# Filling TensorE's gaps with idle matmuls, giving second slabs their own banks, and reordering the first slabs of each layer

## What was changed

- `pe_idle` issues matmuls of 384 columns whose result nobody reads. The mixer gets 10 before the latent queries, 6 after the preparations, 6 after the gate projection and 12 before the first gated chunk; the convolution gets 12 before its last taps and 20 before its output.
- `pe_first` replaces the paired projections of a layer's first slab: for each chunk it waits for the high part, does the two products with it for both column blocks, and only then waits for the low part.
- The second slab of each of these layers writes banks 2 and 3 (2 and 7 in the convolution's output) instead of 0 and 1. The second half of the HGRN values writes banks 6, 7, 2, 3.
- In the convolution the first taps come after the projection `ca` of chunk 2 instead of after `cb` of chunk 1. The output's second slab is split before the layer norm. ScalarE loads the table for Silu before it waits for the first chunk, and makes the high part before the copy that the low part needs.

```diff
--- before.py
+++ after.py
@@ -227,7 +227,7 @@
 
 
 def mix_steps():
-    prep = [[("rope",), ("lsq",)], [("lsum",)], [("lrs",)], [("q",)], [("kv",)], [("qe",)], [("kve",), ("kre",)], [("vml",)],
+    prep = [[("rope",), ("lsq",)], [("lsum",)], [("lrs",)], [("idle", 1, 5, 10)], [("q",)], [("kv",)], [("qe",)], [("kve",), ("kre",)], [("vml",)],
             [("vmle",), ("nsq", 0), ("nsq", 1), ("nsq", 2)], [("nsum", 0), ("nsum", 1), ("nsum", 2)], [("nrs",)],
             [("nsc",), ("ksq", 0), ("ksq", 1)], [("kk",), ("ksum", 0), ("ksum", 1), ("ksq", 2), ("ksq", 3)],
             [("ksum", 2), ("ksum", 3), ("qsq", 0), ("qsq", 1)], [("qsum", 0), ("qsum", 1), ("qsq", 2), ("qsq", 3)],
@@ -247,12 +247,13 @@
     J = behind(jobs(0, 32), *((22 + 4 * i, ("gsq", 2, i)) for i in range(4)))
     out = [x for turns in zip(chunk(0, 8), chunk(1, 8)) for t in turns for x in t]
     out += [x for t in chunk(2) for x in t]
-    out += interleave((prep, 18), (one, 28))
+    out += interleave((prep, 19), (one, 28))
+    out += [("idle", 2, 4, 6)]
     out += interleave((J[:16], 16), (two, 16))
     out += [("zeros",), ("bl", 0), ("bl", 1)]
     out += interleave((J[16:], 19), (three, 34))
-    out += [("w", 14, 0, 4), ("brs",)] + [("w", 14, q, 4) for q in range(1, 4)] + [("bre",)]
-    four = [[("kct",), ("tok", 14)], [("toke", 14), ("gt", 4)], [("csoft",), ("gte", 4)], [("gt", 5)],
+    out += [("w", 14, 0, 4), ("brs",)] + [("w", 14, q, 4) for q in range(1, 4)] + [("idle", 3, 4, 6), ("bre",)]
+    four = [[("kct",), ("tok", 14)], [("toke", 14), ("idle", 4, 1, 12), ("gt", 4)], [("csoft",), ("gte", 4)], [("gt", 5)],
             [("cl",), ("gte", 5)], [("gt", 6)], [("cexp",), ("gte", 6)], [("cw",), ("gt", 7)], [("gte", 7)], [("cT",)], [("cTe",)]]
     passes = [[("wo", c, q)] for c in range(8) for q in range(6)]
     passes = behind(passes, *((6 * c + 6, ("wor", c)) for c in range(7)))
@@ -329,6 +330,8 @@
 
 
 HGRN_STEPS = hgrn_steps()
+
+VALUE_BANKS = ((2, 3, 4, 5), (6, 7, 2, 3))
 
 
 RS = {n: i + 1 for i, n in enumerate((
@@ -536,6 +539,7 @@
     P.spent = {}
 
     P.early = {name: P.split_pos[P.index[slab]] + 1 for name, slab in FIRST.items()}
+    P.early["cout"] = P.split_pos[P.index["cout", 1]]
     P.cw1_spent = {}
     return P
 
@@ -659,10 +663,39 @@
         pass
 
 
-def pe_pair(a, b):
-
-    for _ in zip(a, b):
-        pass
+def pe_first(pe, P, name, slab, keys):
+
+
+    Z, PS = P.Z, P.PS
+    p = P.split_pos[P.index[slab]]
+    wh, wl = P.WH[p % NSPLIT], P.WL[p % NSPLIT]
+    out = []
+    for key in keys:
+        b, before = P.banks.claim_mm(key)
+        pe.wait_ge(Z.evac[b], before)
+        out.append(b)
+    pe.wait_ge(Z.wlo, p + 1)
+    for k in range(KC):
+        high, low = P.hh[:, k, :], P.hl[:, k, :]
+        pe.wait_ge(Z.hh, HH[name] + k + 1)
+        for m, b in enumerate(out):
+            c = slice(128 * m, 128 * m + 128)
+            pe.e.matmul(PS[b][:, :], wh[:, k, c], high, start=k == 0, stop=False)
+            pe.e.matmul(PS[b][:, :], wl[:, k, c], high, start=False, stop=False)
+        pe.wait_ge(Z.hl, HL[name] + k + 1)
+        for m, b in enumerate(out):
+            t = pe.e.matmul(PS[b][:, :], wh[:, k, 128 * m:128 * m + 128], low, start=False, stop=k == KC - 1)
+            if k == KC - 1:
+                t.then_inc(Z.full[b], 1)
+    P.spent[p] = P.banks.full(keys[1])
+
+
+def pe_idle(pe, P, key, b, n):
+
+    _, before = P.banks.claim(("idle", key), b, readers=0, told=False)
+    pe.wait_ge(P.Z.evac[b], before)
+    for _ in range(n):
+        pe.e.matmul(P.PS[b][:, 0:384], P.ones, P.con[:, :], start=True, stop=True)
 
 
 def pe_row_sum(pe, P, name):
@@ -675,11 +708,7 @@
     pe.wait_ge(Z.sq, 8 * n)
     pe.e.matmul(P.PS[b][:, :], P.ones, P.sq[1][:, :], start=False, stop=True).then_inc(Z.full[b], 1)
     if name in FIRST:
-
-        b, before = P.banks.claim(("idle", name), 7, readers=0, told=False)
-        pe.wait_ge(Z.evac[b], before)
-        for _ in range(6):
-            pe.e.matmul(P.PS[b][:, 0:384], P.ones, P.con[:, :], start=True, stop=True)
+        pe_idle(pe, P, name, 7, 6)
 
 
 def normed(P, name):
@@ -690,18 +719,21 @@
 def pe_out(pe, P, name, need):
     for c in range(8):
         if c == 0:
-            pe_pair(*(pe_project(pe, P, (name, m), (name, 0), m, need, parts=8) for m in range(2)))
+            pe_first(pe, P, name, (name, 0), [(name, m) for m in range(2)])
         elif c > 1:
-            pe_whole(pe, P, (name, c), (name, c // 2), c % 2, need)
+
+            pe_whole(pe, P, (name, c), (name, c // 2), c % 2, need, bank={2: 2, 3: 7}.get(c))
 
 
 def pe_ffn(pe, P, name):
     Z, F, f = P.Z, P.F[name], 32 * ("ffn", "m0", "m1").index(name)
-    pe_pair(*(pe_project(pe, P, (name, "up", m), (name + "1", 0), m, normed(P, name), parts=8) for m in range(2)))
+    pe_first(pe, P, name, (name + "1", 0), [(name, "up", m) for m in range(2)])
     for s in FFN_STEPS[1:]:
         for m in range(2):
             if s[0] == "up":
-                pe_whole(pe, P, (name, "up", 2 * s[1] + m), (name + "1", s[1]), m, normed(P, name))
+
+                pe_whole(pe, P, (name, "up", 2 * s[1] + m), (name + "1", s[1]), m, normed(P, name),
+                         bank=2 + m if s[1] == 1 else None)
             else:
                 g, q = s[1:]
                 pe_whole(pe, P, (name, "dn", g, 2 * q + m), (name + "2", 4 * g + q), m,
@@ -739,6 +771,8 @@
                 live[c] = pe_project(pe, P, ("w", c), ("win", PLACE[c] // 2), PLACE[c] % 2, normed(P, "mix"),
                                      M=12 if c == 14 else 128, parts=parts)
             next(live[c])
+        elif kind == "idle":
+            pe_idle(pe, P, *step[1:])
         elif kind == "lsum":
             o, _ = take("cq", 6, told=False)
             x = squares("cq0")
@@ -966,17 +1000,10 @@
         if last:
             t.then_inc(Z.full[b], 1)
 
-    pe_pair(*(pe_project(pe, P, (k, 0), ("cin", 0), m, normed(P, "conv"), parts=8) for m, k in enumerate(("ca", "cb"))))
-    for j in range(KC):
+    pe_first(pe, P, "conv", ("cin", 0), [("ca", 0), ("cb", 0)])
+    def taps(j):
         i = j % 2
-        if j < 7:
-            pe_whole(pe, P, ("ca", j + 1), ("cin", j + 1), 0, normed(P, "conv"))
-            if j == 6:
-                total("mean", 2, P.acc[:, :], (Z.ysum, 5), True, True)
-            pe_whole(pe, P, ("cb", j + 1), ("cin", j + 1), 1, normed(P, "conv"))
         b, before = banks.claim(("tap", j), 4 + i)
-        if j == 7:
-            total("dev", 6, C.y[:, 6, :], (Z.yc, 7), True, False)
         pe.wait_ge(Z.evac[b], before)
         pe.wait_ge(Z.u4[i], 256 * (j // 2 + 1))
         pe.wait_ge(Z.dg, j + 1)
@@ -986,9 +1013,24 @@
                 t = mm(PS[b][32 * g:32 * g + 32, :], C.w4[i][:, q, g, :], C.u4[i][:, g, 4 * q:4 * q + S], start=q == 0,
                        stop=q == n - 1)
         t.then_inc(Z.full[b], 1)
+
+    for j in range(KC):
+        if j < 7:
+            pe_whole(pe, P, ("ca", j + 1), ("cin", j + 1), 0, normed(P, "conv"), bank=2 if j == 0 else None)
+            if j == 1:
+                taps(0)
+            if j == 6:
+                total("mean", 2, P.acc[:, :], (Z.ysum, 5), True, True)
+            pe_whole(pe, P, ("cb", j + 1), ("cin", j + 1), 1, normed(P, "conv"), bank=3 if j == 0 else None)
+        if j == 7:
+            pe_idle(pe, P, "copies", 7, 12)
+            total("dev", 6, C.y[:, 6, :], (Z.yc, 7), True, False)
+        if j:
+            taps(j)
     total("var", 3, P.acc[:, :], (Z.vs, 6), True, False)
     total("dev", 6, C.y[:, 7, :], banks.evac(("tap", 7)), False, True)
     total("var", 3, C.sq[2][:, :], (Z.var_sq, 8), False, True)
+    pe_idle(pe, P, "variance", 7, 20)
     pe_out(pe, P, "cout", normed(P, "cout"))
 
 
@@ -1018,20 +1060,27 @@
             p = P.split_pos[P.index[("hin", 2 * x + half)]]
             wh, wl = (w[p % NSPLIT][:, :, :].rearrange("p (k two) c -> p k (two c)", two=2) for w in (P.WH, P.WL))
             if half == 0:
-                for j in range(4):
-                    _, before = banks.claim(("v", x, j), 2 + j)
-                    pe.wait_ge(Z.evac[2 + j], before)
+                for j, b in enumerate(VALUE_BANKS[x]):
+                    _, before = banks.claim(("v", x, j), b)
+                    pe.wait_ge(Z.evac[b], before)
             pe.wait_ge(Z.wlo, p + 1)
             for i, j in [(i, j) for i in range(4) for j in range(4)] if half == 0 else \
                     [(i, j) for j in range(4) for i in range(4)]:
-                k, tok = 4 * half + i, slice(128 * j, 128 * j + 128)
-                for w in normed(P, "hgrn")(k):
-                    pe.wait_ge(*w)
-                mm(PS[2 + j][:, :], P.hh[:, k, tok], wh[:, i, :], start=k == 0, stop=False)
-                mm(PS[2 + j][:, :], P.hl[:, k, tok], wh[:, i, :], start=False, stop=False)
-                t = mm(PS[2 + j][:, :], P.hh[:, k, tok], wl[:, i, :], start=False, stop=k == 7)
+                k, tok, b = 4 * half + i, slice(128 * j, 128 * j + 128), VALUE_BANKS[x][j]
```

(26 more changed lines are left out.)

## The program it belongs to

```python
def first_block(x, ...):
    h = rms_norm(x, norm1_w)
    cols = split_cols(h @ w_in, IN_SIZES)          # 1024 x 2700
    # four mixers of 4 heads / 256 channels each: short convolution, sparse attention (nsa),
    # latent attention (mla), stick breaking attention
    y = rms_norm(concat(y_a, y_b, y_c, y_d) per group of 256, out_norm_w)
    x = x + y @ w_out
    x = x + square(relu(rms_norm(x, norm2_w) @ ffn_w1)) @ ffn_w2       # 1024 -> 4096 -> 1024
    return x

def second_block(x, c, ...):
    cond = silu(c)
    for i in range(2):
        sh1, sc1, g1, sh2, sc2, g2 = split(cond @ ada_w[i] + ada_b[i])
        h = modulate(rms_norm(x, norm1_g[i]), sh1, sc1)
        y = conformer_conv(h, ...) if i == 0 else hgrn2_mixer(h, ...)
        x = x + g1 * y
        x = x + g2 * sq_relu_mlp(modulate(rms_norm(x, norm2_g[i]), sh2, sc2), w1[i], w2[i])
    return rms_norm(x, final_g)

def conformer_conv(h, w_in, dw_w, dw_b, ln_g, ln_b, w_out):
    a, gate = split(h @ w_in)                      # 1024 -> 2 x 1024
    u = a * sigmoid(gate)
    y = depthwise_conv(u, dw_w, 31 taps) + dw_b
    return silu(layer_norm(y, ln_g, ln_b)) @ w_out
```

## The kernel as it stood

| | |
|---|---|
| median of 3 runs | 2114.16 us (2113.67 to 2115.06) |
| profiled execution: time, span | 2114.9 us, 2113.1 us |
| TensorE busy | 2013.7 us, 95% of the span |
| VectorE busy | 1181.4 us, 56% |
| ScalarE busy | 780.1 us, 37% |
| granted TensorE clock, mean of the span | 0.977 |

### One profiled run, no edit

One profiled execution on the slowest core, in us unless ns is written; L12 is line 12 of the kernel. 1 busy time (PEld: TensorE's weight loads), 2 busy tenths in 40 slices (PEclk: granted clock), 3 DMA queues, 4 the chain that ended last, 5 costly groups with the idle time before them and its releaser, 6 DMA issues.

```text
span 2113.1 us, 22616 instructions
## 1 busy us (share of the span) xinstructions
PE 2013.7 (95%) x9086; PEld 1554.6 (74%) x9086; DVE 1181.4 (56%) x1851; ACT 780.1 (37%) x1063; POOL 0.2 (0%) x4
## 2 busy tenths in 40 slices
PE   5889989899999999979999999999999999999997
PEld 3467656678888866637888888787777777888886
DVE  4125555575656457865656654546777755343434
ACT  4564444442322341154322323433343544232232
POOL 0000000000000000000000000000000000000000
PEclk9899979999999999989999999999999999999999
DMA  6111221135445314422555452221111122222221
GB/s 232 48 40 61 89 90 41 47 143 204 186 188 199 140 63 133 134 79 70 199 192 202 172 215 96 90 79 60 60 60 40 60 100 80 100 89 91 101 79 40
DMA packets 41344, 232.09 MB, mean 110 GB/s; under 512 B 6100, under 2 KB 7028, under 8 KB 15512
## 3 DMA queue, kind: packets, MB, share of 16 engines
q1 hardware_dynamic: 40856, 230.09, 30.1%
q10 hardware_dynamic: 384, 0.55, 0.1%
HBM read 219.84 MB, written 2.11 MB: 105 GB/s over the span
## 4 chain that ended last, share of the span: by engine, by line
PE 87%; DVE 5%; ACT 5%; issue 2%; SPq 1%; DMA 0%; DVEq 0%; ACTq 0%
PE ps L646 23%; PE ps L648 22%; PE ps L647 22%; PE ps L1059 2%; PE ps L827 2%; PE ps L849 2%; PE ps L986 2%; ACT L135 1%; PE ps L1092 1%; PE ps L833 1%; PE ps L1080 1%; PE ps L1030 1%; PE ps L1032 1%; PE ps L1031 1%; PE ps L861 1%
## 5 line engine op out<-in xcount | busy, mean ns | idle before, releaser
L646 PE MATMUL ps<-hh,wh 128*128 128x512 f32 (+1 forms) x1458 | 597.4, 410 | 30.4 <-DVE hl L2191 8.4
L648 PE MATMUL ps<-hh,wl 128*128 128x512 f32 (+1 forms) x1458 | 573.6, 393 | 0.0
L647 PE MATMUL ps<-hl,wh 128*128 128x512 f32 (+1 forms) x1458 | 573.5, 393 | 0.0
L1739 DVE TENSOR_TENSOR wl<-raw,wh 128x2048 fp32r<-128x2048 f32 (+2 forms) x188 | 342.6, 1827 | 164.4 <-ACT wh L139 164.4
L139 ACT ACTIVATE wh<-raw 128x2048 fp32r<-128x2048 f32 (+2 forms) x168 | 284.5, 1697 | 328.6 <-PE ps L648 254.1
L646 PEld LDWEIGHTS ps<-hh,wh 128*128 128x128 f32 (+1 forms) x1458 | 276.6, 190 | 114.1 <-issue 42.8
L648 PEld LDWEIGHTS ps<-hh,wl 128*128 128x128 f32 (+1 forms) x1458 | 276.1, 189 | 60.4
L647 PEld LDWEIGHTS ps<-hl,wh 128*128 128x128 f32 (+1 forms) x1458 | 276.9, 190 | 54.9 <-issue 3.4
L1795 DVE SCALAR_TENSOR_TENSOR xT<-ps,mod,xT 128x512 f32<-128x512 f32 x80 | 59.7, 749 | 158.9 <-PE ps L648 158.5
L648 PE MATMUL ps<-ffnHh,wl 128*128 128x512 f32 x256 | 99.6, 389 | 0.0
L648 PE MATMUL ps<-m0Hh,wl 128*128 128x512 f32 x256 | 99.6, 389 | 0.0
(11 more groups left out here) (361 smaller groups left out, 2529.5 us busy)
## 6 DMA issues: line engine op xcount, KB each, us to landing
raw<-in_m SPq DMA_DIRECT2D x64, 1024.0 KB, 4.9
raw<-in_ada SPq DMA_DIRECT2D x48, 1024.0 KB, 4.8
raw<-in_ffn SPq DMA_DIRECT2D x32, 1024.0 KB, 6.9
raw<-in_hin SPq DMA_DIRECT2D x20, 1024.0 KB, 4.8
raw<-in_win SPq DMA_DIRECT2D x11, 1024.0 KB, 6.7
raw<-in_cin SPq DMA_DIRECT2D x8, 1024.0 KB, 4.9
cus<-cu SPq DMA_DIRECT2D x112, 66.0 KB, 2.0
xT<-in_xT SPq DMA_DIRECT2D x16, 256.0 KB, 4.6
```

The costliest lines, as they stand in the source:

```text
L646: pe.e.matmul(out, wh[:, k, c], xh(k), start=i == 0, stop=False)
L647: pe.e.matmul(out, wh[:, k, c], xl(k), start=False, stop=False)
L648: t = pe.e.matmul(out, wl[:, k, c], xh(k), start=False, stop=i == n - 1)
L1739: t = dve.e.tensor_tensor(P.WL[p % NSPLIT][:, k, :], P.raw[n % NRAW][:, k, :], P.WH[p % NSPLIT][:, k, :].bitcast(F32), ALU.subtract)
```

## Timing with the edit

The kernel needs nearly the same time, 0.46% less.

The changed kernel takes 2104.68 us (median of 5 runs, 2104.42 to 2105.86), the kernel before 2115.06 us in the same runs (2113.67 to 2115.61): ratio 0.9954, 95% interval 0.9942 to 0.9967, so 10.4 us or 0.5% faster. The forecast was 20 us. The profiled execution has a span of 2104.1 us at a mean granted clock of 0.989 (before 2113.1 us at 0.977).

The account below looks back on a forecast made before the run. TensorE, busy for 95% of the span, was taken as the bound, so only its gaps and clock could gain. 10 + 2.8 + 3.8 + 1.5 + 3 + 4.5 - 4 = 21.6 us, taken as 20: 2094 us, range 2083 to 2106.

Parts of the forecast that it names:

- First stretch of the mixer: Mixer, 56 to 100 us: low clock costs 10 us, idle matmuls overrun by 3 us, about 5 us won net.
- Second stretch: Mixer, 265 to 310 us: low clock costs 10 and 5 us, idle matmuls overrun by 6 us, 5 us won net.
- both falls come after TensorE stood idle: Mixer: the clock's falls in both low-clock stretches, costing 10 us and 10 plus 5 us, follow idle time of TensorE.
- Convolution's start: Convolution's first slabs and taps: own banks remove a 2.8 us wait, later first taps hide about 1.5 us of copies.
- Convolution's end: Last taps and output: 3.8 us bank wait removed; idle matmuls overrun by 8 us, net 4 us lost beyond that.
- First slabs: First slabs of five layers: taking high parts first wins about 0.9 us at each, 4.5 us in all.
- 3 us for own banks: Normalised layers other than the convolution: own banks save an estimated 3 us in all.
- Slower, 2123 us: Whole kernel: clock falls all the same, 66 idle matmuls add 20 us, gap savings return 11; chance of slower 0.05.

Follow-up runs that it names:

- run 18: Not a label of a run: part of "would have run 18 us at half clock", where 18 us is a duration.

## Review

### Why the prediction was wrong on the size and right on the direction

What made the kernel faster is the granted clock over one stretch of the mixer. Before, TensorE stood idle for 3.9 us ahead of the mixer's latent queries, and from 61 to 79 us it ran at the half level, 0.50: a 512-column fp32 matmul took about 1.0 us instead of 0.5. Ten idle matmuls in that gap keep the level at 1.00. Added alone to the kernel before they gave 2106.75 us against 2114.51 us, 7.8 of the 10.4 us; taken out of the changed kernel, with the order of everything else kept, they left it at 2114.06 us, no faster than before (ratio 0.9982, 0.9961 to 1.0004). The rest of the change, between the traces of the kernel with only the ten and the changed kernel, comes to 1.7 us: its gains of 6.4 us in the four feed-forward, MLP and HGRN layers are eaten by losses of 3.5 us in the mixer and 1.2 us in the convolution.

The Trainium skill (TensorE: Matmul & The Clock Gate, "What's actually happening") has just two levels, 1.2 and 2.4 GHz; the stretches here agree, with 0.50 and 1.00 and mixtures where a level ends inside one. Its section "HAM oscillation — how this bites in real kernels" prices low-clock time at half of it. An estimate by that is 9 us for the 18 us; the trace of the ten alone shows 7.4 us won at the gate projection.

In that trace the queries start at 65.3 us instead of 61.1 us, so a part of what the clock gave was paid back in idle matmuls and in a piece of projection that now stands ahead of the queries.

Point by point:

- *First stretch of the mixer, 10 us of low clock, net gain about 5 us.* Right: the gate projection came 5.3 us sooner in the changed kernel, 7.4 us with the ten alone. Six further idle matmuls behind the preparations lie between the two figures; they were not run apart, and traces of kernels with the same list up to this point differ by up to 1.7 us here.
- *Second stretch, net gain about 5 us.* Wrong in sign: the lead of 5.3 us at the gate projection was 2.9 us at the end of the mixer. The step that failed is "both falls come after TensorE stood idle", from which it followed that a filled gap would keep the clock. The overrun of the eighteen idle matmuls put there (six behind the gate projection, twelve ahead of the first gated chunk) was judged about right, 6 us (measured 5.7). But with the gap filled and TensorE shown busy without a break from 265 to 288 us, the clock fell at 287 us, in the middle of short attention matmuls, and 290 to 310 us stayed at 0.50. Without these eighteen matmuls the mixer ended 2.5 us sooner. That is not the forecast gain either: the half level then lasted from about 275 to 305 us.
- *Convolution's start: 2.8 us for the bank, 1.5 us for the copies and 0.9 us for the order of the parts won.* Wrong in sign: the stretch grew by 1.4 us. Both waits went, but the prediction read them as TensorE's alone and followed no one else. VectorE works in a fixed order: TensorE's taps added, its own taps, next slab, next gate. The later taps left it idle for 8.99 us, and TensorE then waited 1.8 us for a gated chunk and 1.5 us for its copies, both made late by that. A third wait, 2.9 us for a slab's low part, came because TensorE reached that slab while VectorE was still at its own taps. With the first taps put back, and the own banks kept, the stretch took 120.9 us instead of 124.1 us, so between these two traces the move cost 3.3 us and the rest of the change won 1.9 us. The stretch varies: it took 123.1 to 125.8 us in four traces with the late taps and 122.4 us in the other trace with them back, in which the clock fell during the first taps.
- *Convolution's end: 3.8 us won by the own bank and early split, 4 us lost to idle matmuls that overrun.* Right in sum (0.2 us lost by the forecast, 0.2 us won by the marks: +2.85 us ahead of the first sum of squares and -3.05 us behind it), but by luck, as two misses cancel. Without the twenty idle matmuls ahead of the output the stretch of layer norm and output was 4.15 us shorter, 55.1 us, though it then ran at the half level for some 4 us; before the change it was 62.3 us. So the rest of the change won 7.2 us there, not 3.8: besides the bank's 3.8 us the wait for the first part shrank from 8.4 to 6.2 us. And the idle matmuls lost up to 7.0 us, not 4. The twelve ahead of the last taps were not left out alone, so their 2.85 us are not shown to be theirs: 23.81 us became 26.66 or 26.67 us in every kernel that had them and was 23.86 us in the one with the ten alone, which also lacks the early split.
- *First slabs, 0.9 us each at five layers, and 3 us for own banks.* Right: first slabs start 0.8 us sooner behind the row sum (0.48 us of wait instead of 1.27 us), and bank waits of 1.3, 1.4 and 0.9 us are gone. The four layers beside the convolution won 3.2, 2.1, 1.2 and 0.9 us. The 3.2 us hold 1.1 us that are not the banks': the kernel with the ten alone won them too, since the fall at the end of the mixer that the kernel before shows (0.91 from 411 to 430 us) did not come.
- *Slower, 2123 us, if the clock fell all the same.* The clock did fall all the same in one of the two places of the mixer, and the kernel still came out faster.

In numbers: the forecast sum was 21.6 us and the marks show 9.0 us. The mixer is short by 7.1 us (10 forecast, 2.9 measured) and the convolution's start by 6.6 us (5.2 forecast, a loss of 1.4 measured); together 13.7 us, of which the other terms, 1.2 us better than forecast, give back their part. With the eighteen, the late taps and the twenty all undone the kernel took 2097.06 us, 7.6 us below the changed one. Not all of that was missing from the forecast, which had already counted the twenty as a loss. By the single runs the eighteen (2.5 us) and the late taps (3.3 us) account for 5.8 of the 13.7 us. The rest is gain that no run gave: 4.7 us in the mixer, where the lead at its end was 5.3 us even without the eighteen, and 3.3 us at the convolution's start, where 1.9 us were won instead of 5.2. That 2104.68 us lies inside the range of 2083 to 2106 us is owed to the width of that range: two of its terms came out with the wrong sign.

### What to carry to other kernels

Price an idle matmul against the moment at which real work could start, not against the gap that the trace shows: ten of them ahead of work that would have run 18 us at half clock were worth 7.8 us, twenty that overran by 6 us ahead of work that lost 2 us to the clock cost 4.15 us. Look also at what follows the gap: in this kernel the clock stayed in the place where 512-column matmuls followed, and fell 5 us later, with no gap at all, in the place where short ones did. And before work of the bounding engine is moved later, read what waits for it: an engine at 56% busy that serves in a fixed order turned a move of half a block into two new waits, 1.8 and 1.5 us, and lost 3.3 us.

### What the runs showed of the hardware

- The clock's fall at a given place is not certain. The kernel without the ten idle matmuls took 2112.9 to 2116.4 us in seven of ten executions and 2099.8 to 2100.3 us in three, at mean clocks of 0.982 to 0.983 and 0.990. Where these three kept the clock is not known, as no trace of one was taken. The 14 us between the two groups are more than the 5.6 us that the fall at 61 us cost up to the gate projection, so it was probably more than this one fall. The three were faster than the changed kernel, which took 2104.42 to 2105.86 us in all five of its executions.
- The same wait brought a fall in one kernel and none in another. Ahead of the first taps, behind a wait of 3.2 us for the copies, the clock fell to 0.50 in the kernel with the three parts undone, and behind 3.4 us it stayed at 1.00 with the taps back alone. Behind the wait of 2.75 us for `cu` it stayed at 1.00 in the kernel before and was at 0.50 from 786 to 788 us in the one with the ten alone.
- The clock fell with no idle time ahead of it: from 1.00 to 0.50 at 287 us of the changed kernel, with TensorE shown busy from 265 us on, 5 us into a run of short matmuls; the three other traces with the eighteen idle matmuls show the same. The forecast had tied falls to gaps. Whether these matmuls are the cause, and by which property, was not tested.
- A busy share near full did not bring the clock back soon either: in the changed kernel TensorE was busy for 9.31 of the 10 us from 290 us and for all 10 from 300 us, and both windows show 0.50. Behind the convolution's layer norm, without the twenty, it was back 4.4 us after the first of the 512-column matmuls. The mixer's work from 290 to 310 us is 40 matmuls with 64 to 256 columns and 12 with 512.
- A mean clock of 0.984 belonged to the fastest kernel (2097.06 us) and 0.989 to the changed one (2104.68 us): the mean also rises with clock that idle matmuls keep without a gain in time.
